# One more slab of the MLP's first matrix as half-depth products, and two slabs' units on the first two token tiles ahead of the last tile's products

## The edit

Only slab (0, 0) of each layer stays ordinary, so 15 of 16 slabs are halved. Its products on tiles 0 to 2 come first (6 in place of 12), then a pair of units that holds slabs 1 and 2 on tiles 0 and 1, then slab 0's two products on tile 3, then the same two slabs' units on tiles 2 and 3, then both units of slab 3. On VectorE the token sums of tiles 0 and 1 go between and behind the first six products' results, the last tile's norm behind them, and the token sums of tiles 2 and 3 behind the first pair. The weight sums wait for an output product of the stage before in place of the last norm.

```diff
--- before.py
+++ after.py
@@ -189,8 +189,10 @@
         return known.get(("slot", name), (0, 1))
 
     B_FIRST = [(g, tt) for tt in range(TT) for g in (3, 2)]
-    UP_FIRST = [(ocp, tt, 2 * ocp + n) for ts_ in ((0, 1, 2), (3,)) for ocp in (0, 1) for tt in ts_ for n in (0, 1)]
-    HALVED = [(fb, ocp) for fb in range(4) for ocp in range(4) if (fb, ocp) not in ((0, 0), (0, 1))]
+    UP_FIRST = [(0, tt, n) for tt in (0, 1, 2) for n in (0, 1)]
+    UP_NEXT = [(0, 3, n) for n in (0, 1)]
+    HALVED = [(fb, ocp) for fb in range(4) for ocp in range(4) if (fb, ocp) != (0, 0)]
+    PAIRS = [[((1, 0), (2, 0)), ((1, 1), (2, 1)), ((3, 0), (3, 1))]] + [[((ocp, 0), (ocp, 1)) for ocp in range(4)]] * 3
     FB_ORDER = [(jp, tt, j) for jp in range(NJ // 2) for tt in range(TT) for j in (2 * jp, 2 * jp + 1)]
     TJ_ORDER = [(j // 2, tt, j) for tt in range(TT) for j in range(NJ)]
     G_ORDER = (3, 2, 1, 0)
@@ -221,7 +223,7 @@
             n = HALVED.index((fb, ocp))
             if n >= 2:
                 w.wait_ge(*done(("up", l) + HALVED[n - 2] + ("last",)))
-            w.wait_ge(*done(("h", l, "mlp", TT - 1, NJ - 1)))
+            w.wait_ge(*done(("out", l, 1, TT - 1)))
             S = Sm[n % 2]
             a11, a21, a12, a22 = v[:, 0:4, 0:128], v[:, 0:4, 128:256], v[:, 4:8, 0:128], v[:, 4:8, 128:256]
             for i, (dst, p, q, op) in enumerate(((S[:, 0], a21, a22, ALU.add), (S[:, 1], S[:, 0], a11, ALU.subtract),
@@ -550,9 +552,11 @@
                     if n in (2, 4):
                         norm_sums(l, "mlp", 3, n // 4)
                     proj(("up", l, fb, oc, tt), ("up", l, fb, ocp), (oc % 2) * 128, (l, "mlp"), tt)
-                for ocp in range(4):
-                    if (fb, ocp) in HALVED:
-                        halved(l, fb, ((ocp, 0), (ocp, 1)))
+                for i, units in enumerate(PAIRS[fb]):
+                    halved(l, fb, units)
+                    if fb == 0 and i == 0:
+                        for ocp, tt, oc in UP_NEXT:
+                            proj(("up", l, fb, oc, tt), ("up", l, fb, ocp), (oc % 2) * 128, (l, "mlp"), tt)
                 for jp, tt, j in (TJ_ORDER if fb == 3 else FB_ORDER):
                     if fb == 3 and j in (3, 5) and tt >= 1:
                         norm_sums(l, "ple", tt - 1, j // 4)
@@ -663,8 +667,14 @@
                 e.activation(out=TF[:, t, :], in_=ps[bank_of((0,) + u)][:], func=AF.Copy).then_inc(act_done, up("act", ("copied",) + u))
             return {u: tf_held.index(("TS",) + u) for u in us}, {u: tf_reserve(("U2",) + u) for u in us}
 
+        def over_zero(l, fb, oc, tt):
+            name = ("up", l, fb, oc, tt)
+            t = tf_take(name)
+            w.wait_ge(*done(name))
+            e.activation(out=TF[:, t, :], in_=ps[bank_of(name)][:], func=AF.Relu).then_inc(act_done, up("act", ("TF", name)))
+
         def halved(l, fb):
-            pairs = [[(l, fb, ocp, p) for p in range(2)] for ocp in range(4) if (fb, ocp) in HALVED]
+            pairs = [[(l, fb) + u for u in units] for units in PAIRS[fb]]
             places = copies(pairs[0])
             for i, us in enumerate(pairs):
                 first, second = places
@@ -677,11 +687,16 @@
                 for u in us:
                     w.wait_ge(*done(("C12",) + u))
                     relu_square(("TS",) + u, first[u], TF[:, first[u], :], u, 2 * u[2], 2 * u[3], [])
-                if i + 1 < len(pairs):
+                late = fb == 0 and i == 0
+                if i + 1 < len(pairs) and not late:
                     places = copies(pairs[i + 1])
                 for u in us:
                     w.wait_ge(*done(("C21",) + u))
                     relu_square(("U2",) + u, second[u], TF[:, second[u], :], u, 2 * u[2] + 1, 2 * u[3] + 1, [])
+                if late:
+                    for ocp, tt, oc in UP_NEXT:
+                        over_zero(l, fb, oc, tt)
+                    places = copies(pairs[i + 1])
 
         def conv_square(l, i):
             for half, func in ((0, AF.Copy), (1, AF.Square)):
@@ -761,10 +776,7 @@
                         squares(l, "mlp", 3, n // 2)
                     if n == 4:
                         root(l, "mlp", 3)
-                    name = ("up", l, fb, oc, tt)
-                    t = tf_take(name)
-                    w.wait_ge(*done(name))
-                    e.activation(out=TF[:, t, :], in_=ps[bank_of(name)][:], func=AF.Relu).then_inc(act_done, up("act", ("TF", name)))
+                    over_zero(l, fb, oc, tt)
                 halved(l, fb)
             for tt in range(TT - 1):
                 norm(l, "ple", tt)
@@ -1078,19 +1090,22 @@
                 add_x(("out", l, j, tt), ("x", l, "mlp", tt, j), j, tt)
             for fb in range(4):
                 for n, (ocp, tt, oc) in enumerate(UP_FIRST if fb == 0 else ()):
-                    if n == 5:
-                        norm(l, "mlp", 3, V_NMLP, ("M g", l, 3, NJ - 1, 3))
-                    if n in (7, 8, 9, 11, 12, 13):
-                        token_sums(l, n // 11, (n - 7) % 4)
+                    if n < 3:
+                        token_sums(l, 0, n)
                     if oc == 0:
                         bank_ready(("out", l, NJ - 1, tt))
                     gated(("up", l, fb, oc, tt), ("up", l, fb, oc, tt), Mb[:, tt, oc, :], ("act", l, fb, oc, tt))
                 if fb == 0:
-                    for p in range(2):
-                        token_sums(l, p, 3)
-                for ocp in range(4):
-                    if (fb, ocp) in HALVED:
-                        halved(l, fb, ((ocp, 0), (ocp, 1)))
+                    token_sums(l, 0, 3)
+                    norm(l, "mlp", 3, V_NMLP, ("M g", l, 3, NJ - 1, 3))
+                for i, units in enumerate(PAIRS[fb]):
+                    halved(l, fb, units)
+                    if fb == 0 and i == 0:
+                        for k in range(4):
+                            token_sums(l, 1, k)
+                        bank_ready(("out", l, NJ - 1, 3))
+                        for ocp, tt, oc in UP_NEXT:
+                            gated(("up", l, fb, oc, tt), ("up", l, fb, oc, tt), Mb[:, tt, oc, :], ("act", l, fb, oc, tt))
                 for jp, tt, j in (TJ_ORDER if fb == 3 else FB_ORDER):
                     if fb == 3 and j == 7 and tt >= 1:
                         norm(l, "ple", tt - 1, V_NPLE, ("up", l, 3, NJ - 1, tt - 1))
```

## What the kernel has to compute

```python
D_MODEL = 1024; SEQ = 2048; DEPTH = 4; D_FF = 4 * D_MODEL

def rms_norm(x, g):
    xf = x.astype(jnp.float32)
    y = xf * lax.rsqrt(jnp.mean(xf * xf, axis=-1, keepdims=True) + EPS)
    return (y * g.astype(jnp.float32)).astype(x.dtype)

def reference(x, p, ...):
    for i in range(DEPTH):
        ...
        h = rms_norm(x, norm_mlp[i])
        x = x + jnp.square(jax.nn.relu(h @ w_up[i])) @ w_down[i]
        ...
```

## Baseline

| | us |
|---|---|
| time, median of 2 (4662.68 to 4663.24) | 4662.96 |
| profiled execution, its own time | 4663.24 |
| its span on the slowest core | 4661.7 |
| TensorE matmuls busy | 4571.3 (98%) |
| VectorE busy | 2773.2 (59%) |
| ScalarE busy | 1565.6 (34%) |
| GpSimd busy | 580.4 (12%) |

### Its profile

How to read it: one execution, slowest core, us unless ns; L and a number is a source line. 1 busy time by engine, 2 the same in 40 slices (tenths; PEclk the granted TensorE clock), 3 DMA queues, 4 the chain that set the end, 5 groups by cost and what they waited for, 6 DMA issues and landing times.

```text
span 4661.7 us, 63415 instructions; the slowest of 8 cores (4654.7 to 4661.7 us)
## 1 busy us (share of the span) xinstructions
PE 4571.3 (98%) x21488; PEld 2122.6 (46%) x21924; DVE 2773.2 (59%) x4043; ACT 1565.6 (34%) x2693; POOL 580.4 (12%) x646
## 2 busy tenths in 40 slices
PE   6999999999999999999999999999999999999998
PEld 2445444444444544444445454444444445444443
DVE  4566656556746665555674666655576566665557
ACT  3341122334434113333433411333353331142235
POOL 0021002220001100222002010111200201012210
PEclk9999999999999999999999999999999999999999
DMA  6232322224323241222442424222334142422231
GB/s 135 59 67 47 95 51 40 37 42 86 93 58 77 37 112 33 41 46 38 94 99 40 80 37 110 37 45 41 57 85 95 28 80 37 109 43 40 41 55 73
DMA packets 132072, 293.41 MB, mean 63 GB/s; under 512 B 74672, under 2 KB 80304, under 8 KB 126896
## 3 DMA queue, kind: packets, MB, share of 16 engines
q0 software_dynamic: 51792, 178.58, 23.9%
q1 hardware_dynamic: 79968, 110.75, 7.5%
HBM read 417.51 MB, written 50.33 MB: 100 GB/s over the span
## 4 chain that ended last, share of the span: by engine, by line
PE 95%; DVE 2%; issue 1%; ACT 1%; DMA 1%; SPq 0%; DVEq 0%; ACTq 0%
PE ps L373 76%; PE ps L422 14%; PE ps L517 2%; PE ps L390 2%; PE ps L454 1%; DMA X_sb<-x_tiles 1%; DVE hT_sb L804 1%; PE ps L463 1%; ACT TB_sb L618 0%; PE ps L533 0%; DVE GX_sb L1021 0%; DVE X_sb L804 0%; ACT L627 0%; DVE TF_sb L1107 0%; DVE TF_sb L878 0%
## 5 line engine op out<-in xcount | busy, mean ns | idle before, releaser
L373 PE MATMUL ps<-hT_sb,ring_sb 128*128 128x512 bf16 x8034 | 1859.7, 380 | 14.7 <-DVE GX_sb L1021 3.7
L373 PEld LDWEIGHTS ps<-hT_sb,ring_sb 128*128 128x128 bf16 x8192 | 799.9, 98 | 966.9 <-issue 23.2
L373 PE MATMUL ps<-M_sb,ring_sb 128*128 128x512 bf16 x5012 | 1109.8, 379 | 6.2 <-DVE M_sb L898 0.4
L606 ACT ACTIVATE TF_sb<-ps 128x512 f32<-128x512 f32 x768 | 453.1, 595 | 1438.7 <-PE ps L373 1324.6
L829 DVE TENSOR_TENSOR X_sb<-ps,X_sb 128x512 f32<-128x512 f32 x640 | 438.1, 691 | 608.5 <-PE ps L373 608.5
L373 PEld LDWEIGHTS ps<-M_sb,ring_sb 128*128 128x128 bf16 x5120 | 499.8, 98 | 606.8 <-issue 6.4
L878 DVE TENSOR_TENSOR TF_sb<-ps,TF_sb 128x512 f32<-128x512 f32 x560 | 380.8, 689 | 231.2 <-ACT M_sb L655 123.5
L821 DVE TENSOR_TENSOR TF_sb<-ps,TF_sb 128x512 f32<-128x512 f32 x384 | 265.4, 691 | 399.5 <-PE ps L373 381.0
L422 PE MATMUL ps<-hT_sb,ring_sb 128*128 128x512 bf16 x1312 | 315.2, 379 | 1.7
L618 ACT ACTIVATE TB_sb<-X_sb 128x512 bf16<-128x512 f32 x416 | 229.5, 618 | 254.8 <-PE ps L390 196.9
L804 DVE SCALAR_TENSOR_TENSOR hT_sb<-X_sb,vecs_sb,TF_sb 128x512 bf16<-128x512 f32 x384 | 258.4, 746 | 65.4 <-ACT TF_sb L630 44.4
(11 more groups left out here) (122 smaller groups left out, 3547.2 us busy)
## 6 DMA issues: line engine op xcount, KB each, us to landing
ring_sb<-w_in_slabs POOLq DMA_DIRECT2D x120, 512.0 KB, 7.8
ring_sb<-w_up_slabs POOLq DMA_DIRECT2D x64, 512.0 KB, 5.4
ring_sb<-w_down_slabs POOLq DMA_DIRECT2D x64, 512.0 KB, 5.6
x_kept<-X_sb SPq DMA_DIRECT2D x12, 2048.0 KB, 7.2
X_sb<-x_kept SPq DMA_DIRECT2D x12, 2048.0 KB, 21.3
ring_sb<-w_branch_slabs POOLq DMA_DIRECT2D x32, 512.0 KB, 5.7
X_sb<-x_tiles SPq DMA_DIRECT2D x7, 2048.0 KB, 28.3
glu_kept<-GA_sb SPq DMA_DIRECT2D x16, 512.0 KB, 5.0
```

The costliest lines, as they stand in the source:

```text
L373: ins = e.matmul(ps[b][:], lhsT=lt, rhs=rt, start=(i == 0), stop=(i == n - 1))
L606: e.activation(out=TF[:, t, :], in_=ps[bank_of(name)][:], func=func).then_inc(act_done, up("act", ("TF", name), ("freed", name)))
```

## Measured

New time over old: 1.0112, so slower.

The changed kernel is slower: its time is 1.0112 of the kernel before, with an interval of 1.0068 to 1.0156.

A forecast was written before the change was run, and what follows sets the result against it. TensorE was taken to bound the stage: 1.7 us won against waits of 6.0 loses 4.3 a layer, 17 in all, less about 0.9 a layer, so 13 to 17. Forecast 4677 us, between 4664 and 4688.

The forecast's parts named there:

- The direction: Whole kernel: slower, 4677 us, 0.3%; the opposite case, both waits hidden, gave 4656 us; within 2% had chance 0.985.
- two waits: New TensorE waits in each layer, one for VectorE and one for GpSimd, 6.0 us a layer together.
- the lower end of the forecast, 13: Loss of 17 us in all, less about 0.9 a layer for short waits of the old first halved pair.
- The wait behind VectorE: First pair, at P5: TensorE waits about 3.6 us for the first sum, which comes only behind the last norm.
- The wait behind GpSimd: Slab 3's weight sums, reusing slab 1's buffer: wanted after 2.6 us, they take 4.9, so TensorE waits about 2.4 us.
- The saved matmuls: 8 of 64 matmuls fewer from one slab in each layer, 0.217 us each: 1.7 us a layer, 6.9 in all.

## Review

### Why the prediction was wrong

The forecast was a loss of 13 to 17 us, to 4677 us and at most 4688; the loss was 38.5 us, to 4701.2. The direction and two waits were right, though both were sized too small; the sum lacked a third wait and the price of the clock. On core 4, which has no stretch at 0.81, the terms are 2.8 and 2.2 us more for the two waits, 7.1 for the third and 10.0 for the clock, which takes the lower end of the forecast, 13, to about 35; measured were 34.8.

**Main cause.** The new order makes TensorE wait three times in each layer's MLP where it had waited once, for 0.9 us: 4.3 us behind VectorE (17.2 in all four layers, 3.7 before), 2.9 to 3.0 us behind GpSimd (11.8), and 1.7 us for late squares (7.1); and behind the longer two, mostly behind the first of them, the clock runs at half for a stretch (10.0 us). The 32 matmuls saved give back 6.9. With the three causes cut together (parts of the norm and of the weight sums left out), the clock stayed full and the kernel took 4653.7 us, 47.5 less, and 9.0 less than before the change.

**The wait behind VectorE was forecast at 3.6 us and was 4.3.** The mechanism was right: the last tile's norm, 5.4 us, stands in VectorE's order ahead of its sums for the first pair of half-depth units. With seven eighths of that norm left out, the wait went and the kernel took 4678.8 us in place of 4701.2. The 0.7 us that was missing belongs to the third cause, the early weight sums on GpSimd: with those of slabs 1 and 2 cut to a quarter, the wait was 3.6 us, as forecast.

**The wait behind GpSimd was forecast at 2.4 us and was 2.9 to 3.0.** Slabs 1 and 2 end together, so slab 3's sums have no free buffer until just before they are wanted. With three of slab 3's four sum operations left out the wait was gone and the kernel took 4683.0 us, in one run. The size was off since the four sums took from 742.58 to 747.71 on core 2, 5.1 us, and not 4.9 (one of them lay beside a VectorE operation and took 1.42 us in place of 1.15), and the hand-over between the engines was counted as nothing: TensorE went on at 747.96, 0.25 us behind the last sum.

**The saved matmuls were worth what was forecast,** 6.9 us, as far as the runs show (the row that it was read from has 95 records in 20.88 us, where twelve products are 96 matmuls): with all three causes cut the kernel took 9.0 us less than before the change, where the matmuls and the 3.7 us of waits at the old first pair would make 10.6.

**What failed: the changed start condition of the weight sums was taken as free.** The forecast looked only at whether the sums would be ready, not at what they would run beside. They now start before the last norm and lie beside the norm of tile 2 on VectorE, which took 9.46 us in place of 5.38. The residual sum behind it, the squares and the norm's sums on TensorE came late, 7.1 us in all. With the sums of slabs 1 and 2 cut to a quarter the norm took 5.38 us again and the kernel 4687.3; with the early start alone put into the kernel before, the norm took 11.82 us and the kernel about 19 us more, as both slabs' sums lie beside the norm there. The sign was in the profile before: token sums took 1.57 us beside weight sums and 1.21 without them, and a weight sum up to 2.14 in place of 1.16. The Trainium skill says in "SBUF — State Buffer", section "Who interferes with whom", that a VectorE instruction with two SBUF inputs contends with a GpSimd instruction that reads SBUF, since both go through one shared read port. The norm's step has two (the residual and the root), and by that rule, applied to the moved sums, the forecast would have had this term; the runs agree with the contention, and do not show which port it is.

**What failed: the waits were priced at their length alone.** Before the change every window of 20 us of core 4 in the MLPs reads 1.00; after it five are at 0.94 or less and lack 10.0 us (about 9 of it while TensorE was at work). Matmuls behind a wait of 2.96 us came 0.43 us apart in place of 0.216, which is TensorE's lower level, 1.2 GHz. It needs the waits: with all three causes cut, the granted clock reads 1.00 at each MLP's start. It does not need the longest of them: with the wait behind VectorE gone, three of four layers still had a low stretch, after the wait of 2.9 us for GpSimd. Priced so, the sum is 7.1 + 13.5 + 11.8 + 10.0 - 6.9 = 35.5 us, against 34.8 on that core.

**What stays open.** In three of the seven runs of the changed kernel behind the ratio, one pair of cores had a lower mean clock (0.982 to 0.989), and they took 21 to 52 us more than the median of the rest; in the one that has a trace this is a stretch at 0.81. Together with the kernels with one cause cut, and without runs in which a whole die was held, it was 7 of 21 runs; with all three causes cut it was none of 9. The kernel before shows none of this kind in the 11 runs of the table, yet three others of it took 4684.0, 4710.7 and 4750.6 us; in the last two all four cores of a die were held, and of the first the cores are not on record. Whether the waits bring these stretches about is not shown: no run was made to test it.

### What to carry to other kernels

When work is moved to cover a wait, list for each engine not only when its results are due but what will run beside them: here GpSimd sums that started earlier slowed the VectorE step that the whole chain hung on. In a kernel whose TensorE hardly rests, price new waits of 3 to 4 us at their length and, as an estimate from this one case, about a third more for the clock behind them (10.0 us on 32.4 here). The saving here was 1.7 us a layer, too small to pay for one such wait; a pair made of two slabs also needs the buffers of two slabs to come free together.

### What the runs showed of the hardware

Contention of VectorE and GpSimd goes both ways and is large: the norm's operation (bf16 from two float32 operands in SBUF, 128x512) went from 0.67 us between starts to 1.48 where weight sums ran beside it nearly all the time, and a weight sum (bf16, 128x512) from 1.16 to 1.60.

Waits of 0.9 us left the clock full in the kernel before; of 2.9 us some did and some did not: in the changed kernel, on core 2 in the first layer, the matmuls behind a wait of 2.95 us came at the full rate, on core 0 behind 2.96 us at half. Length alone does not settle it at 4 us either: in the kernel before with early weight sums, the wait of 4.08 us in the first layer on core 0 left the clock full, and those in the other three layers did not. Behind waits of 4.3 us it fell in every layer of the changed kernel, on all eight cores.

The stretch at 0.81 on core 2 lies in the third layer, from about 3036 to 3198 us, on cores 2 and 3 and not on 0 and 1 of the same die. It began some 9 us after the wait of 4.3 us had ended, before the wait for the weight sums; in between lay a stretch at half, the 0.84 of the first window below, and about 5 us at full clock:

```profile
3027.08 3.39 PE L424 MATMUL ps<-GX_sb,GA_sb 128*128 128x512 bf16 x8 [4.30 <-DVE TF_sb L890]
```

```profile
3020.00:3030.00 10.00, 5.70 (x20) 2.10 (x19) 8.22 (x12) 2.48 (x5) 0.00 (x0) 0.84 0.00 0
3030.00:3040.00 10.00, 9.95 (x44) 4.42 (x44) 8.61 (x12) 5.48 (x10) 0.00 (x0) 0.93 0.00 2
3040.00:3100.00 60.00, 57.23 (x216) 23.75 (x220) 27.84 (x41) 16.81 (x29) 12.06 (x13) 0.81 0.27 44
3100.00:3180.00 80.00, 79.47 (x300) 33.14 (x305) 33.37 (x50) 20.03 (x34) 16.52 (x17) 0.81 0.17 27
3180.00:3200.00 20.00, 19.91 (x78) 8.38 (x78) 12.04 (x19) 12.59 (x22) 1.06 (x2) 0.83 0.29 52
```

Its matmuls come 0.26 us apart. The Trainium skill tells in "TensorE: Matmul & The Clock Gate", section "Seeing it yourself", of a peak-current limiter that takes a die to 13/16, that is 0.81, of the clock; the level agrees with this row, while here only two of the die's four cores were held there.
